# The mLSTM scan's sums of log f made at once and its inter product beside the transposes' copy, and the router's token form a tile ahead

## The chip, the cores and the metric

The kernel runs on one core of a Trainium2 chip. The metric is the device time of one execution in microseconds (us); smaller is better. Before the change the median of three runs is 2750.79 us (2749.36 to 2751.54).

## What is computed

Two layers of a transformer-like block act on 512 tokens of width 1024: 256 context tokens (tiles 0 and 1 of 128 tokens) and 256 latent tokens (tiles 2 and 3). Layer 1, the last, needs an output for the latent tokens only. Each layer has three token mixers (window attention with sinks, differential attention, and a bidirectional mLSTM) merged by gates, and then a mixture of 64 experts with routing by groups, beside a shared expert. The change touches the mLSTM scan and the stage that holds the shared expert and the routing. The scan, for a chunk of 128 tokens, is

```
def step(carry, inp):
    c_st, n_st, m_st = carry
    qc, kc, vc, ic, fc = inp                      # fc = log f, ic = log i
    bcum = jnp.cumsum(fc, axis=-1)
    dmat = jnp.where(tril, bcum[..., :, None] - bcum[..., None, :] + ic[..., None, :], -jnp.inf)
    inter = bcum + m_st[..., None]
    m_t = jnp.maximum(inter, jnp.max(dmat, axis=-1))
    s = jnp.einsum('bhtd,bhsd->bhts', qc, kc) * jnp.exp(dmat - m_t[..., None])
    a_inter = jnp.exp(inter - m_t)
    num = jnp.einsum('bhts,bhse->bhte', s, vc) + a_inter[..., None] * jnp.einsum('bhtd,bhde->bhte', qc, c_st)
    den = jnp.sum(s, axis=-1) + a_inter * jnp.einsum('bhtd,bhd->bht', qc, n_st)
    h_out = num / jnp.maximum(jnp.abs(den), jnp.exp(-m_t))[..., None]
    b_last = bcum[..., -1]
    gsum = b_last[..., None] - bcum + ic
    m_new = jnp.maximum(b_last + m_st, jnp.max(gsum, axis=-1))
    decay = jnp.exp(b_last + m_st - m_new)
    wk = jnp.exp(gsum - m_new[..., None])[..., None] * kc
    c_new = decay[..., None, None] * c_st + jnp.einsum('bhtd,bhte->bhde', wk, vc)
```

run forwards over context and latent chunks and backwards over both, with 4 heads of width 128. The normalizer n_st is kept as a 129th column of the state, since v has a column of ones.

## The kernel before, in words

A layer is a sequence of blocks, in each of which every engine has a program of its own; the engines meet through semaphores, and a block ends when all are done. In each layer the order is: norm, projections, attention A, attention B, the mLSTM scan, merge, and then the experts' part (shared expert with routing, expert blocks, combination). What an engine does next is fixed by the order written in its program; there is no planner around the change, apart from the plan of weight pieces that the experts' stage streams.

**The scan** (`mlstm_stage`, from L1057) has 8 steps u = 0 to 7, alternating between the two directions (d = u % 2): forwards tiles 0, 1, 2, 3 and backwards 1, 0, 3, 2. `outs` are the steps that give an output: all 8 in layer 0, steps 4 to 7 in layer 1. The last two steps (LASTS = 6) update no state. PSUM has 8 banks, four for each direction: b0 to b3 (`banks`).

TensorE's program, for each u: `start(u)` waits until VectorE has updated the state of step u - 2, makes the sums of log f of this tile (L1116 running sum with a triangular matrix, L1117 total with ones) into b2, and the scores q times k (L1120) into b1. Then it waits for VectorE's diagonal matrix DG and broadcasts it over the partitions with a product by ones (L1162) into b0. Then `rest(u - 1)`: it transposes the probabilities of the step before (L1131) into b0, waits for ScalarE's copy of them (L1295), makes the intra products, probabilities times v (L1138), into b2, the inter products, q times the state (L1141), into b0, and, once ScalarE has copied the intra products to NUM (L1301), the state product wk times v (L1151) into b2.

VectorE's program, for each u: `begin(u)` copies the sums from PSUM (L1188), subtracts them from log i (L1189) and multiplies with the identity into DG (L1192). `probabilities(u - 1)` multiplies scores and exponentials (L1219), and makes wk (L1222). `maxima(u)` reduces the broadcast rows (L1200) and computes the small statistics up to L1211. `output(u - 1)` adds the inter products, scaled by AIN, to NUM (L1238, four instructions), and normalizes. `state(u - 1)` updates the state (L1259, four instructions). ScalarE copies, and computes the exponentials `exps(u + 1)` (L1288, L1289).

In layer 0 the first four steps also carry fill work: the modulation's products (`ModFill`, L424), VectorE's addition of the bias (L435), a small transposing product (L443 or L446), and VectorE's `store_cols` (L466) at the head of `output`. TensorE waits for that copy (`wait_cols`) before it goes on to the intra products. Its weights come by SP's queue in two ring buffers.

**The shared expert with routing** (`shared_route_stage`, from L1674). For each of nt tiles (4 in layer 0, 2 in layer 1) TensorE makes the token form (`token_form`, L1863: 8 transposes of the activations), `gate_up` (L1869), `act_t` (L1876, the activation's transposes) and `down` (L1886). ScalarE copies the token form (`token`, L1999 and L2000), from where SP writes it to memory as h_rows (L1766), applies silu (L2006, L2007), copies actT (L2011) and stores the shared result (L2015, L2016). GpSimd makes silu times up (L2042), for which `act_t` waits. Between these lie the steps of the routing: VectorE's top-k chain up to the expert mask, `ranks_in_expert`, `compare` and `reorder` on TensorE, and then `slot_tokens` (L1933): 11 batches in layer 0 and 8 in layer 1, each a product of token numbers with a one-hot that VectorE makes (L1841). There are two buffers of one-hots, so one-hot c waits for the slot product c - 2. After the last of them come `places` (L1921) and VectorE's tables, and with them the block ends and the next begins with GpSimd's gathers of h_rows (L2100).

SP issues the prefetch of 8 (layer 0) expert pieces of 1 MB at the stage's beginning, then the writes of h_rows, each when ScalarE has its copy, and then waits for the last `down` before it issues the remaining pieces (L1759); the following stage streams the others as buffers come free.

## Time and profile before

| quantity | value |
|---|---|
| median of three runs | 2750.79 us |
| profiled execution, its own time | 2749.36 us |
| its span | 2747.5 us |
| scan, layer 0 | 452 to 567.4 us |
| scan, layer 1 | 1917 to 2001.5 us |
| routing, layer 0 | about 876 to 972 us |
| routing, layer 1 | about 2162 to 2214 us |
| TensorE, VectorE, ScalarE, GpSimd busy | 83%, 37%, 23%, 6% of the span |

Times in the profile are counted from the span's start. PE is TensorE's matmuls, PEld its weight loads, DVE VectorE, ACT ScalarE, POOL GpSimd, SP the engine that issues most DMAs. A row of a timeline merges like instructions that follow each other: start, busy us, engine, line, operation, output and input, shape and count, and in brackets how long the engine was idle before and what ended the wait. An f32 matmul has two records. The granted clock is a share of TensorE's full speed (2.4 GHz): 1.00 is the upper level, 0.50 the lower.

### The profile page before, as it was taken

The page shows a single profiled execution, that of the slowest core. Times are in us where ns is not written, and L with a number is a line of the kernel's source. Part 1 is how long each engine was busy: PE and PEld are TensorE (multiplying, and loading weights), DVE is VectorE, ACT ScalarE, POOL GpSimd, SP SyncE. Part 2 cuts the span into 40 slices and gives each one's busy share as a digit, 9 for nine tenths or more (in the row PEclk, how much of TensorE's full clock was granted, in tenths as well). Part 3 has the DMA queues.
Part 4 walks back from the last instruction along what each step waited for, and adds up shares of the span by engine and source line. Part 5 has one row for each costly group of instructions (what it writes and reads, how often), then busy time and mean ns, then how long its engine had stood idle before and what let it go on. Part 6 is the DMA issues. An engine that isn't in the chain of part 4 may idle for free. (4 is left out here: it accounts for less than half of the span.)

```text
span 2747.5 us, 33155 instructions
## 1 busy us (share of the span) xinstructions
PE 2271.8 (83%) x12300; PEld 1385.2 (50%) x12300; DVE 1009.4 (37%) x2126; ACT 629.8 (23%) x1290; POOL 161.7 (6%) x159
## 2 busy tenths in 40 slices
PE   4999886779998879988998519986689879788885
PEld 3887544568876444333333218864567534333332
DVE  3412644663343423111111185135664423122223
ACT  2322343132223111111111014234153311111111
POOL 0000000000000111111111230000000010000000
PEclk7999887879999989999999859997689989999997
DMA  5112453125723178999999572220024669999995
GB/s 240 66 55 111 183 216 124 62 92 206 274 117 135 73 278 349 420 420 418 415 413 410 237 274 95 76 77 1 0 98 180 251 247 384 420 419 419 419 418 220
DMA packets 95778, 639.75 MB, mean 233 GB/s; under 512 B 15168, under 2 KB 15168, under 8 KB 38656
## 3 DMA queue, kind: packets, MB, share of 16 engines
q1 hardware_dynamic: 74160, 578.85, 52.5%
q0 software_dynamic: 21456, 58.75, 5.6%
q8 instruction: 100, 1.64, 0.2%
q14 instruction: 62, 0.51, 0.1%
HBM read 606.57 MB, written 50.36 MB: 239 GB/s over the span
## 5 line engine op out<-in xcount | busy, mean ns | idle before, releaser
L2137 PE MATMUL banks<-weights,gatheredT 128*32 128x512 f32 (+2 forms) x1544 | 297.9, 602 | 29.9 <-DMA weights<-in_wexp 28.3
L2408 PE MATMUL banks<-weights,gatheredT 128*32 128x512 f32 (+1 forms) x1136 | 199.9, 644 | 52.7 <-DMA weights<-in_wexp 46.9
L352 PE MATMUL banks<-weights_r,hT_high 128*128 128x512 f32 (+1 forms) x592 | 228.8, 386 | 0.0
L2137 PEld LDWEIGHTS banks<-weights,gatheredT 128*32 128x32 f32 (+2 forms) x1544 | 103.2, 127 | 213.2 <-issue 209.7
L2160 PE MATMUL banks<-weights,actT 128*32 128x512 f32 (+2 forms) x688 | 152.1, 606 | 9.3 <-DMA more_weights<-in_wexp 5.0
L2408 PEld LDWEIGHTS banks<-weights,gatheredT 128*32 128x32 f32 (+1 forms) x1136 | 57.8, 124 | 174.0 <-issue 174.0
L350 PE MATMUL banks<-hT_high,weights_high_in 128*128 128x512 f32 (+1 forms) x336 | 127.6, 380 | 15.1 <-DVE weights_r L379 15.1
L2232 DVE COPY actT<-banks 128x256 f32<-128x256 f32 x44 | 18.7, 425 | 315.3 <-PE banks L2147 315.3
L379 DVE TENSOR_TENSOR weights_r<-weights,weights_high_in 128x512 fp32r<-128x512 f32 (+1 forms) x128 | 79.5, 658 | 135.4 <-ACT weights_high_in L372 135.4
L352 PEld LDWEIGHTS banks<-weights_r,hT_high 128*128 128x128 f32 x592 | 113.5, 192 | 21.6
L352 PE MATMUL banks<-hT_high,weights_r 128*128 128x512 f32 (+1 forms) x336 | 122.9, 366 | 0.0
L352 PE MATMUL banks<-hT_r,weights_high_in 128*128 128x512 f32 (+1 forms) x336 | 122.7, 365 | 0.0
L350 PE MATMUL banks<-weights_high_merge,hT_high 128*128 128x512 f32 x288 | 114.1, 396 | 4.9 <-DVE weights_r L379 4.9
L352 PE MATMUL banks<-weights_high_merge,hT_r 128*128 128x512 f32 x288 | 116.1, 403 | 0.0
L2042 POOL TENSOR_TENSOR weights<-weights 128x256 f32<-128x256 f32 x6 | 10.4, 1727 | 1534.8 <-ACT weights L2007 1534.8
L2519 DVE COPY actT<-banks 128x256 f32<-128x256 f32 x29 | 12.3, 424 | 240.4 <-PE banks L2419 240.4
L372 ACT ACTIVATE weights_high_merge<-weights 128x512 fp32r<-128x512 f32 x144 | 85.4, 627 | 45.5 <-PE banks L352 16.3
L379 DVE TENSOR_TENSOR weights_r<-weights,weights_high_merge 128x512 fp32r<-128x512 f32 x144 | 92.7, 689 | 7.7 <-ACT weights_high_merge L372 7.6
L352 PE MATMUL banks<-weights_high_in,hT_r 128*128 128x512 f32 (+1 forms) x256 | 93.8, 366 | 0.0
L350 PE MATMUL banks<-weights_high_in,hT_high 128*128 128x512 f32 (+1 forms) x256 | 92.4, 361 | 0.0
L2194 ACT ACTIVATE silu<-banks 128x256 f32<-128x256 f32 x44 | 16.9, 384 | 318.6 <-PE banks L2137 318.6
L594 PE MATMUL banks<-inv_rms_diag_mix,x_resident 128*128 128x128 f32 x128 | 19.2, 324 | 84.7 <-DVE inv_rms_diag_mix L578 84.7
(462 smaller groups left out, 4177.0 us busy)
## 6 DMA issues: line engine op xcount, KB each, us to landing
weights<-in_wexp SPq DMA_DIRECT2D x308, 1024.0 KB, 26.9
weights<-in_wseq SPq DMA_DIRECT2D x44, 2048.0 KB
more_weights<-in_wexp SPq DMA_DIRECT2D x52, 1024.0 KB, 27.0
weights<-in_wseq SPq DMA_DIRECT2D x14, 3072.0 KB
y_rows<-constants SPq DMA_DIRECT2D x4, 5632.0 KB, 25.0
x_resident<-in_wexp SPq DMA_DIRECT2D x12, 1024.0 KB, 27.8
constants<-in_wexp SPq DMA_DIRECT2D x12, 1024.0 KB, 28.0
h_rows<-weights SPq DMA_DIRECT2D x6, 512.0 KB, 4.2
```

The costliest lines, as they stand in the source:

```text
L350: T.matmul(out, lh, rh, start=start, stop=False)
L352: return T.matmul(out, *second, start=False, stop=False), T.matmul(out, *third, start=False, stop=stop)
L372: self.e.A.activation(self.high[:, b, 0:width], w[:, at:at + width], ACT.Copy).then_inc(self.s_high, 1)
L379: self.e.V.tensor_tensor(self.e.ring_low[n % RING][:, at:at + width], w[:, at:at + width], self.high[:, b, 0:width].bitcast(F32), ALU.subt ...
L594: last = T.matmul(PS[:, 2 * i + k // 4, (k % 4) * P:(k % 4) * P + P], e.X[:, t, k * P:k * P + P], dg[:, i], start=True, stop=True)
L2042: G.tensor_tensor(ac[:, i % 2], sl[:, i % 2], up[:, i % 2], ALU.mult).then_inc(s_ac, 1)
L2137: last = T.matmul(PS[at:at + many, 2 + p, :], b.xT[:, p, 4 * c + k, at:at + many], weights(rank, c, k), start=c == k == 0, stop=c == 1 and ...
L2160: last = T.matmul(PS[at:at + many, 4 + j, :], b.acT[:, p, k, at:at + many], weights(rank, 2, 2 * k + j), start=k == 0, stop=k == 1)
L2194: A.activation(b.sl[:, p], PS[:, 2 + p, 0:DE], ACT.Silu).then_inc(s_sl, 1)
L2232: V.tensor_copy(b.acT[:, p].rearrange("p k t -> p (k t)"), PS[:, 6, 0:2 * P]).then_inc(s_at, 1)
L2408: last = T.matmul(PS[at:at + many, 2 + p, :], b.xT[:, p, 4 * c + k, at:at + many], weights(rank, c, k), start=c == k == 0, stop=c == 1 and ...
L2519: V.tensor_copy(b.acT[:, p].rearrange("p k t -> p (k t)"), actT_ps(p)).then_inc(s_at, 1)
```

## The change

In the scan:

- The sums of log f of all tiles and both directions are made by four matmuls ahead of the first step, copied once to CUM, and subtracted from log i once (RI). The two matmuls, the copy and the subtraction of each step go away.
- `begin(u)` is now only the diagonal; it is called for step 0 ahead of the loop, and for u + 1 between `maxima(u)` and `output(u - 1)`.
- The probabilities are transposed into b2 instead of b0. The inter products (L1141) now follow directly, into b0, ahead of the wait for ScalarE's copy, and the intra products come after them into b2.
- ScalarE copies the inter products (not the intra ones) to NUM, with the scale AIN, in four instructions rather than two. VectorE adds the intra products from PSUM with two tensor_tensor of 128x258 rather than four scalar_tensor_tensor of 128x129.
- The state product goes to b0 instead of b2.

In the routing: `token_form(1)` moves from between `compare` and `reorder` to between `gate_up(0)` and `act_t(0)`. From tile 1 on the order is gate_up(i), a slot product, token_form(i + 1) where there is such a tile, a slot product, act_t(i), a slot product, down(i); before, tile 1 had one slot product fewer, and the token form and one slot product stood ahead of gate_up. ScalarE's copies follow the same order.

```diff
+        CUM = e.sb(st, f"c_sums{l}", [P, 2, 2, TT, 4])
+        RI = e.sb(st, f"c_in_less_sum{l}", [P, 2, TT, 4])
...
+        sums = PS[:, 2, 0:16 * TT].rearrange("p (d i t h) -> p d i t h", d=2, i=2, t=TT)
...
             def start(u):
                 d, t = steps[u]
                 b0, b1, b2, b3 = banks(u)
-                tri = e.cst[:, (C_LE if d == 0 else C_GE):(C_LE if d == 0 else C_GE) + P]
                 if u >= 2:
                     pe.wait_ge(s_st, u - 1)
-                T.matmul(PS[:, b2, 0:4], tri, logf[:, t, d], start=True, stop=True)
-                T.matmul(PS[:, b2, 4:8], e.ones, logf[:, t, d], start=True, stop=True).then_inc(s_cum, 1)
                 if u in outs:
                     for h in range(4):
                         last = T.matmul(PS[:, b1, h * P:h * P + P], m.cqT[:, h, t * P:t * P + P],
...
                 if u in outs:
                     o = outs.index(u)
                     pe.wait_ge(s_p, o + 1)
+                    if o >= 2:
+                        pe.wait_ge(s_nd, o - 1)
                     for h in range(4):
-                        last = T.transpose(PS[:, b0, h * P:h * P + P], DM[:, d, h], e.ident)
+                        last = T.transpose(PS[:, b2, h * P:h * P + P], DM[:, d, h], e.ident)
                     last.then_inc(s_tr, 1)
+                    for h in range(4):
+                        last = T.matmul(num_bank(b0, h), m.cqT[:, h, t * P:t * P + P], CC[:, d, h], start=True, stop=True)
+                    last.then_inc(s_ni, 1)
                     if u < fills:
                         e.fill.transpose(pe, b3)
                         e.fill.wait_cols(pe)
                     pe.wait_ge(s_pt, o + 1)
                     for h in range(4):
                         last = T.matmul(num_bank(b2, h), PTT[:, d, h], m.cv[:, t, h], start=True, stop=True)
-                    last.then_inc(s_ni, 1)
-                    for h in range(4):
-                        last = T.matmul(num_bank(b0, h), m.cqT[:, h, t * P:t * P + P], CC[:, d, h], start=True, stop=True)
                     last.then_inc(s_nm, 1)
                 if u >= LASTS:
                     return
...
                     pe.wait_ge(s_ie, o + 1)
                 pe.wait_ge(s_wk, u + 1)
                 for h in range(4):
-                    last = T.matmul(num_bank(b2, h), WK[:, d, h], m.cv[:, t, h], start=True, stop=True)
+                    last = T.matmul(num_bank(b0, h), WK[:, d, h], m.cv[:, t, h], start=True, stop=True)
                 last.then_inc(s_ds, 1)
 
             pe.wait_ge(s_f2, 2)
+            for d in range(2):
+                tri = e.cst[:, (C_LE if d == 0 else C_GE):(C_LE if d == 0 else C_GE) + P]
+                for i, of in enumerate((tri, e.ones)):
+                    last = T.matmul(sums[:, d, i], of, logf[:, :, d], start=True, stop=True)
+            last.then_inc(s_cum, 1)
...
+            dve.wait_ge(s_cum, 1)
+            e.vlink(V.tensor_copy(CUM[:], sums))
+            for d in range(2):
+                last = V.tensor_tensor(RI[:, d], gates[:, :, 2 * d], CUM[:, d, 0], ALU.subtract)
+            e.vlink(last)
+
             def begin(u):
                 d, t = steps[u]
-                z = Z[:, d]
-                dve.wait_ge(s_cum, u + 1)
-                e.vlink(V.tensor_copy(z[:, BCUM:BCUM + 2].rearrange("p a h -> p (a h)"), PS[:, banks(u)[2], 0:8]))
-                e.vlink(V.tensor_tensor(z[:, RR], gates[:, t, 2 * d], z[:, BCUM], ALU.subtract))
                 if u >= 2:
                     dve.wait_ge(s_rbc, u - 1)
-                V.tensor_tensor(DG[:, d], e.bc(e.ident.unsqueeze(1), P, 4, P), e.bc(z[:, RR].unsqueeze(2), P, 4, P),
+                V.tensor_tensor(DG[:, d], e.bc(e.ident.unsqueeze(1), P, 4, P), e.bc(RI[:, d, t].unsqueeze(2), P, 4, P),
                                 ALU.mult).then_inc(s_r, 1)
...
-                for h in range(4):
-                    last = V.scalar_tensor_tensor(num[:, h], num_bank(b0, h), z[:, AIN, h:h + 1], num[:, h],
-                                                  ALU.mult, ALU.add)
+                for i in range(2):
+                    last = V.tensor_tensor(num[:, 2 * i:2 * i + 2], num[:, 2 * i:2 * i + 2], num_pair(b2, i), ALU.add)
...
+            begin(0)
             for u in range(NSTEP + 1):
-                if u < NSTEP:
-                    begin(u)
                 if u >= 1:
                     probabilities(u - 1)
                 if u < NSTEP:
                     maxima(u)
+                if u + 1 < NSTEP:
+                    begin(u + 1)
                 if u >= 1:
                     if u - 1 in outs:
                         output(u - 1)
...
-                    A.activation(PTT[:, u % 2].rearrange("p h t -> p (h t)"), PS[:, banks(u)[0], :], ACT.Copy
+                    A.activation(PTT[:, u % 2].rearrange("p h t -> p (h t)"), PS[:, banks(u)[2], :], ACT.Copy
                                  ).then_inc(s_pt, 1)
                     act.wait_ge(s_ni, outs.index(u) + 1)
                     if u >= 2:
                         act.wait_ge(s_st, u - 1)
-                    for i in range(2):
-                        last = A.activation(NUM[:, u % 2, 2 * i:2 * i + 2], num_pair(banks(u)[2], i), ACT.Copy)
+                    for h in range(4):
+                        last = A.activation(NUM[:, u % 2, h], num_bank(banks(u)[0], h), ACT.Copy, scale=Z[:, u % 2, AIN, h:h + 1])
                     last.then_inc(s_ie, 1)
...
         w = e.chunk_ready(pe, n)
 
         gate_up(0)
+        token_form(1)
         act_t(0)
         ranks_in_expert()
         down(0)
         compare()
-        token_form(1)
         reorder()
         pe.wait_ge(s_phv, 1)
-        gate_up(1)
-        slot_tokens()
-        act_t(1)
-        slot_tokens()
-        down(1)
-        for i in range(2, nt):
-            token_form(i)
+        for i in range(1, nt):
+            gate_up(i)
             slot_tokens()
-            gate_up(i)
+            if i + 1 < nt:
+                token_form(i + 1)
             slot_tokens()
             act_t(i)
             slot_tokens()
 
         token(0)
         silu(0)
+        token(1)
         act_t(0)
         act.wait_ge(s_tp, 1)
         for i in range(0, nt, 2):
             A.activation(posT[0:NE, i * P:i * P + 2 * P], PS[0:NE, pair_bank(i), 256:512], ACT.Copy).then_inc(s_pT, 1)
-        token(1)
         store(0)
         for i in range(1, nt):
-            if i > 1:
-                token(i)
             silu(i)
+            if i + 1 < nt:
+                token(i + 1)
             act_t(i)
             store(i)
         if r.adding:
```

## Rows read from the trace of the kernel before

**Rows 1.** Table by stretch: length, each engine's busy us, granted clock, DMA share, GB/s.

```profile
452.00:567.40 115.40, 80.71 (x404) 56.89 (x404) 71.63 (x235) 21.98 (x67) 0.00 (x0) 0.75 0.15 55
...
890.00:972.00 82.00, 66.66 (x359) 35.91 (x357) 39.02 (x107) 14.81 (x33) 8.27 (x4) 0.88 0.24 98
...
972.00:1560.00 588.00, 529.20 (x2966) 215.03 (x2966) 114.79 (x223) 69.45 (x132) 89.10 (x88) 0.97 0.95 385
...
1917.00:2001.50 84.50, 52.92 (x208) 40.55 (x208) 49.46 (x165) 15.60 (x42) 0.00 (x0) 0.66 0.00 1
```

**Rows 2.** TensorE's waits, first expert stage: line, releaser, us in total, times, longest.

```profile
PE banks L2137 <- DMA weights<-in_wexp: 28.3, 23, 2.4
```

**Rows 3.** Timeline, layer 1, scan step 6: start, us, engine, line, [idle before].

```profile
1965.77 0.59 PE L1116 MATMUL banks<-logf,constants 128*128 128x4 f32 x2 [2.57 <-DVE c_state L1259]
...
1966.65 2.05 PE L1120 MATMUL banks<-ckT,cqT 128*128 128x128 f32 x8
...
1967.29 0.69 DVE L1192 TENSOR_TENSOR diag<-constants,c_stats 128x512 f32<-128x512 f32 x1
...
1968.49 1.92 PE L1162 MATMUL banks<-diag,constants 128*128 128x512 f32 x2
...
1970.20 1.06 PE L1131 MATMUL banks<-constants,decay 128*128 128x128 f32 x4
...
1970.45 0.69 DVE L1200 TENSOR_REDUCE c_stats<-banks 128x4 f32<-128x512 f32 x1 [1.07 <-PE banks L1162]
...
1971.95 2.09 PE L1138 MATMUL banks<-cv,c_probsT 128*128 128x129 f32 x8 [0.69 <-ACT c_probsT L1295]
...
1973.31 0.16 DVE L1211 TENSOR_TENSOR c_stats<-c_stats 128x4 f32<-128x4 f32 x1
...
1973.83 1.93 PE L1141 MATMUL banks<-c_state,cqT 128*128 128x129 f32 x8
...
1974.07 0.66 ACT L1301 ACTIVATE num<-banks 128x258 f32<-128x258 f32 x2 [2.18 <-PE banks L1138]
...
1974.62 1.27 ACT L1288 ACTIVATE decay<-decay,c_stats 128x128 f32<-128x128 f32 x4
...
1975.79 1.13 DVE L1238 SCALAR_TENSOR_TENSOR num<-banks,c_stats,num 128x129 f32<-128x129 f32 x4 [2.33 <-PE banks L1141]
...
1978.17 1.12 DVE L1259 SCALAR_TENSOR_TENSOR c_state<-c_state,c_stats,banks 128x129 f32<-128x129 f32 x4
```

**Rows 4.** Timeline, layer 1, scan step 3, which has no output.

```profile
1939.97 0.38 PE L1116 MATMUL banks<-logf,constants 128*128 128x4 f32 x2 [1.22 <-DVE c_state L1259]
...
1942.01 2.07 PE L1162 MATMUL banks<-diag,constants 128*128 128x512 f32 x2 [1.44 <-DVE diag L1192]
...
1945.62 1.13 DVE L1259 SCALAR_TENSOR_TENSOR c_state<-c_state,c_stats,banks 128x129 f32<-128x129 f32 x4 [0.33 <-PE banks L1151]
```

**Rows 5.** Timeline, layer 0, scan step 2, which carries fill work.

```profile
486.18 0.16 DVE L466 COPY mod_cols<-banks 128x8 f32<-128x8 f32 x1
...
487.38 1.61 PE L1141 MATMUL banks<-c_state,cqT 128*128 128x129 f32 x8
...
492.14 1.13 DVE L1259 SCALAR_TENSOR_TENSOR c_state<-c_state,c_stats,banks 128x129 f32<-128x129 f32 x4 [0.64 <-PE banks L1151]
```

**Rows 6.** Timeline, layer 0, routing: tiles 2 and 3 and the last slots.

```profile
937.99 2.29 DVE L1841 TENSOR_TENSOR moe_rows<-moe_constants,weights 128x2048 f16<-128x2048 f32 x1 [5.06 <-PE banks L1933]
...
938.34 2.52 POOL L2042 TENSOR_TENSOR weights<-weights 128x256 f32<-128x256 f32 x1 [15.36 <-ACT weights L2007]
...
940.91 0.44 PE L1876 MATMUL banks<-constants,weights 128*128 128x128 f32 x2 [2.97 <-POOL weights L2042]
...
946.97 1.04 PE L1863 MATMUL banks<-constants,hT 128*128 128x128 f32 x8
...
966.22 0.94 PE L1933 MATMUL banks<-token_id,moe_rows 128*128 128x1 f16 x32
...
969.15 0.59 PE L1933 MATMUL banks<-token_id,moe_rows 128*128 128x1 f16 x16 [1.99 <-DVE moe_rows L1841]
```

12 lines of the change are left out of this document (6 added, 6 removed).

## The prediction

> **What bounds the kernel now.** I read first the table by stretch [rows 1], then TensorE's waits in the first expert stage [rows 2], then the timeline of the two scans and of the routing. The table has the two scans, the first routing and the first expert stage. In the expert stage (972 to 1560) the DMA queues are 95% busy and TensorE 90%; what TensorE waits for there is weights, 28.3 us in 23 waits [rows 2]. The stage is a stream whose end hangs on when it starts, so whatever is saved before it should survive. In the two scans (452 to 567.4 and 1917 to 2001.5) nothing is full: TensorE 70% and 63%, VectorE 62% and 59%, DMA 15% and 0, the granted clock 0.75 and 0.66, so a mixture of the two levels. They are bound by a chain of hand-overs, 8 steps each. In the routing (890 to 972) TensorE is busy 81% and waits for GpSimd.
>
> **The scan's step as it is** [rows 3], step 6 of layer 1, wholly at the lower level (1.2 GHz). The state is done (t = 0 at 1965.72), TensorE makes the sums of log f (1965.77), the scores (1966.65), and broadcasts the diagonal (1968.49), which VectorE can reduce at 1970.45, t = 4.73. The maxima end at 1973.46, t = 7.74. TensorE meanwhile transposes (1970.20), waits 0.69 for the copy, makes the intra products (1971.95) and then the inter products (1973.83). Only at t = 10.07 (1975.79) can VectorE add the two; state update at 12.45, end at 13.58. VectorE is idle 2.33 before the addition.
>
> **Front of a step.** The two sums matmuls go from it: 0.88 at the lower level [rows 3], some 0.45 at the upper, where one takes 0.38 [rows 4]. The copy, the subtraction and the diagonal's multiply also leave the front. In step 6 the diagonal was ready 0.5 before TensorE got to it (1967.98 against 1968.49), so only the sums count: the reduction comes at t = 0.05 + (1970.45 - 1966.65) = 3.85, against 4.73. In steps without scores (layer 1, steps 0 to 3) TensorE waits 1.44 for the diagonal [rows 4], and there it all counts.
>
> **The diagonal's new place** is between the maxima and the output: 0.61 of VectorE (0.69, less the overlap of neighbours). In step 6 it lies in the 2.33 of idle time; in fast and in fill steps it is paid.
>
> **Middle.** Inter products now follow the transposes at once, beside ScalarE's copy. Transposes at t = 3.6 (0.88 earlier than 4.48), inter at 4.6, intra at 6.5, VectorE may add at 8.6 (the 1.96 from 1973.83 to 1975.79), against 10.07. ScalarE copies NUM with four scaled instructions in place of two (0.66 both). The nearest form is the four exponentials, 1.27 [rows 3], so 0.6 dearer; it starts at 6.6, behind the inter products, and is done at 7.9, under the intra products, which end at 8.4. At the upper level these take half and the copy ends 0.2 after them: a price of 0.2. Without that cover 0.6 a step, 7 in all over 12 steps. The exponentials queued behind it on ScalarE end by 9.4, before VectorE wants them at 11.7.
>
> **The addition.** Four instructions, 1.13, become two of 128x258. No row has this form. Below it lies one 128x129 instruction of these four (0.28 apart, so 0.6 for two), above it a 128x512 one of 0.69, so 1.4 for two. By elements (0.61 per 512) I take 0.75 for both, a gain of 0.4; the ends are gains of 0.5 and -0.25, so +8 over 12 steps at worst.
>
> **State product.** It moves to the inter products' banks and waits for ScalarE's copy as before. In step 6 it ends near 9.7, before VectorE wants it.
>
> **Sum of step 6:** 8.6 + 0.75 + 0.61 + 0.61 + 1.13 = 11.7 against 13.58, a gain of 1.9.
>
> **Sum of layer 1.** The start has four sums matmuls, not two, in front of the first diagonal, a loss of 0.85, all exposed. Step 3 now takes 6.83 (from 1939.97 to the state's end at 1946.75 and a hand-over of 0.05). After: 0.05, then 3.61 from the broadcast to the state update less its 0.33 of idle time, the diagonal 0.61, update 1.13 and hand-over [rows 4], 5.1. Step 2 is alike; I take 1.6 each. Step 4 has scores but no output yet: by whether its scores run at the upper (1.1) or the lower level (2.05), a gain of 0.1 to a loss of 0.6; I take a loss of 0.2. Step 5, at mixed clock, gains 0.4 (front 0.45, addition 0.4, less the exposed diagonal). Step 6 gains 1.9. Step 7 and the tail: 1.4 for the middle and 0.4 for the addition, then once more in the tail, where everything is on the path, 0.7 (the copy's gap) and 0.4; 2.9. In sum **7.4**.
>
> **Sum of layer 0.** Steps 1 to 4 carry fill work for the modulation. There the products wait for VectorE's small copy behind the maxima (486.18), and from there to the state update it is 5.96: intra, inter, fill, state [rows 5]. The inter products leave this stretch (1.6 here, 1.9 wholly at the lower level), the diagonal (0.61) enters it ahead of that copy. Step 1: gain 1.2, less the start's 0.85. Steps 2 and 3: 0.45 at the front and 0.8 each (1.6 less 0.61, and 0.2 for a clock that I don't know). Step 4, with no fill behind: 0.45 and 1.3. Step 5: between 0.15, if its products fall to the lower level, and 1.3; I take 0.75. Step 6: 0.6. Step 7 and the tail 2.9. Sum 0.35 + 2.5 + 1.75 + 0.75 + 0.6 + 2.9 = **8.9**.
>
> **Routing.** Now each tile from the third on has a token form (8 transposes) and a slot product before its gate and up products: 946.97 to 948.25, 1.28 [rows 6]. Then TensorE waits 2.97 for GpSimd's product. The change puts the next tile's token form (1.04) and a second slot product into that wait. Gain 1.28 twice in layer 0. Token form 1 leaves the place before the reordering, where ScalarE's copy is the next to be late: 0 to 1.04, I take 0.55 in layer 0 and 0.8 in layer 1; it goes beneath the wait of tile 0. On ScalarE the two copies of a token form come before actT's, done by 3.0 of 3.5, so hidden; the rows' DMAs on SP are issued earlier and only wait for those copies. One more slot product is done before the end: the last one-hot, 2.29, is then no longer made while TensorE waits (966.22 to 969.15), a further 2.5 in layer 0 and 1.1 in layer 1, where a one-hot is half as long.
> The end of the shared products, which lets SP issue three more weight pieces, comes 3.1 earlier; the routing tables 5.6. The first gather then queues behind more of these pieces, so between 3.1 and 5.6; I take 3.1, since the DMA queues are full from there on. Layer 1 gains 1.9. Routing: **5.0**.
>
> **Sum:** 7.4 + 8.9 + 5.0 = 21.3. Against the profiled execution's own 2749.36 (span 2747.5, 1.86 around it) that is 2728.1; the median is 1.43 higher, so 2729.5.
>
> **Rivals.**
> *A. The one-hots shut GpSimd out.* GpSimd's product takes 2.52 where it meets a one-hot, and ends 0.58 after it: 937.99 + 2.29 = 940.28, against 940.86 [rows 6]. It stood still while VectorE's instruction ran. Now two slot products come back to back, so a second one-hot is ready when the first ends. If GpSimd doesn't get in between, the wait grows by 2.3 for each of tiles 1 to 3 in layer 0 and 1.15 in layer 1. The shared products end 3.8 later than now, the tables 1.3 later; the routing then costs some 2.5 in layer 0 and gains 0.7 in layer 1. Total gain 14.5, 2736. For it: neighbours on VectorE overlap by some 0.08, so the port may never come free. Against it: no row has GpSimd waiting across two one-hots.
> The Trainium skill's page "SBUF — State Buffer", section "Who interferes with whom", says that a VectorE instruction with two SBUF inputs and a GpSimd instruction that reads SBUF exclude each other for a whole instruction, the second to issue waiting. The row above agrees (0.58 after the end). By that rule a later one-hot that issues after GpSimd asked would have to wait for it, which speaks for my forecast; if order of start alone counts, the rival holds.
>
> *B. The routing's gain is hidden.* The stream absorbs it (the pieces are late anyway), and only the scans count: 16.3, 2734.5. For it the DMA's 95% in the stage. Against it: the stream itself starts with the stage.
>
> *C. Slower: the clock.* Place: the scans' steps that run at the upper level now, about half of layer 0's stretch (mean 0.75) and a third of layer 1's (0.66). TensorE is busy 80.7 and 52.9 there; if the finer waits keep it at the lower level throughout, some 40 and 17 us of busy time would double. Half of this is on the chain, so +28, less 21: 2757.5. It decides once more than 42 us of upper-level work falls. Against it: the change shortens TensorE's idle gaps and leaves its work, so more of the upper level is as likely; both scans going up in step 7 would bring 5 more.
>
> *D. No such effect in the scan*, as the additions take 1.4 and fast steps pay copy and diagonal: gain of some 8 in all, 2743.
>
> **How the numbers follow.** Forecast 42%; A 30%; B 10%; D 12%; C 3%; a further gain by clock 3%. The forecast's own range is 2724 to 2734; the whole takes in A, B and the lower part of D: 2722 to 2740. A change under 0.2% (5.5 us) can't be told from none. Faster by more: all but C and the tail of D, 92%; within: 5%; slower: 3%.
>
> **What would show it.** Right: in step 6 of layer 1 the broadcast within 2.0 of the state's end, inter products directly behind the transposes, the addition at t = 8.6 and no idle time longer than 1.2 before it, the step 11.7; scans of some 106 and 77 us. GpSimd's product 2.5 as now; 4.8 would show A. Wrong: an addition of 128x258 above 0.6, VectorE waiting for ScalarE's scaled copy, a mean clock in the scans lower than 0.75 and 0.66, or the gather's start earlier while the expert stage is longer by as much.

## The result, and the profile after

The changed kernel takes 2710.12 us (median of 4 runs, 2707.26 to 2710.48), and the kernel before, beside it, 2751.16. The ratio is 0.9848 with an interval of 0.9831 to 0.9865, a gain of 41 us. The forecast was a gain of 21.3 and 2729.5 us, with a range of 2722 to 2740: the sign was right, the size was half of what came, and the time fell outside the range. The profiled execution took 2707.26 us with a span of 2705.5.

First the table by stretch of the changed kernel, with the columns of [rows 1]: the scan of layer 0, the routing, the first expert stage, the scan of layer 1.

```profile
448.00:547.40 99.40, 70.00 (x380) 49.24 (x380) 66.90 (x206) 26.34 (x82) 0.00 (x0) 0.82 0.17 64
872.00:946.00 74.00, 63.18 (x355) 34.43 (x353) 38.83 (x96) 13.21 (x29) 8.44 (x5) 0.88 0.23 88
946.00:1534.00 588.00, 530.28 (x2966) 215.78 (x2966) 114.84 (x223) 69.51 (x132) 89.23 (x88) 0.97 0.95 387
1893.00:1961.00 68.00, 39.73 (x184) 29.98 (x184) 45.59 (x144) 17.44 (x49) 0.00 (x0) 0.75 0.00 1
```

The scans are 16.0 and 16.5 us shorter than in [rows 1], and their granted clock stands at 0.82 and 0.75 where it was 0.75 and 0.66. TensorE's busy time in layer 1 fell from 52.9 to 39.7 with 24 fewer matmul records; by their rows the sums are worth about 4 of these 13 us, and the rest is the same work at the upper level. The expert stage is 588 us long as before, at the same 95% of the DMA queues: it only starts earlier. (Both windows were set to 588. Measured from the first gather to the stage's last product of the gathered tokens, it is 573.98 before and 573.78 after.)

Now layer 1's step 6 of the changed kernel, to hold against [rows 3]. The state of the step before ends at 1936.48, which is t = 0.

```profile
1936.54 1.16 PE L1121 MATMUL banks<-ckT,cqT 128*128 128x128 f32 x8 [2.42 <-DVE c_state L1268]
...
1937.53 1.63 PE L1170 MATMUL banks<-diag,constants 128*128 128x512 f32 x2
...
1938.96 1.06 PE L1134 MATMUL banks<-constants,decay 128*128 128x128 f32 x4
...
1939.20 0.69 DVE L1210 TENSOR_REDUCE c_stats<-banks 128x4 f32<-128x512 f32 x1 [1.20 <-PE banks L1170]
...
1939.81 1.74 PE L1137 MATMUL banks<-c_state,cqT 128*128 128x129 f32 x8
...
1941.39 1.06 PE L1144 MATMUL banks<-cv,c_probsT 128*128 128x129 f32 x8
...
1941.59 1.15 ACT L1311 ACTIVATE num<-banks,c_stats 128x129 f32<-128x129 f32 x4 [0.94 <-PE banks L1137]
...
1942.14 0.69 DVE L1202 TENSOR_TENSOR diag<-constants,c_in_less_sum 128x512 f32<-128x512 f32 x1
...
1942.79 1.16 PE L1154 MATMUL banks<-cv,wk 128*128 128x129 f32 x8 [0.34 <-ACT num L1311]
1942.84 0.76 DVE L1248 TENSOR_TENSOR num<-num,banks 128x258 f32<-128x258 f32 x2
...
1944.85 1.12 DVE L1268 SCALAR_TENSOR_TENSOR c_state<-c_state,c_stats,banks 128x129 f32<-128x129 f32 x4
```

The order is the one foreseen: scores, broadcast, transposes, inter products right behind them, intra products, and VectorE goes from the maxima over the diagonal to the addition with no idle time. The two additions take 0.76 (0.75 was taken), the four scaled copies 1.15 (1.27 was the nearest row). But the addition begins at t = 6.36, not 8.6, and the step takes 9.48, not 11.7. The reader sees why in the durations of equal work: the scores 1.16 against 2.05, the intra products 1.06 against 2.09. Step 6 of the kernel before ran at the lower level up to its inter products [rows 3], and its granted clock was 0.62 on the mean; its state products, behind them, took 1.24 and so ran at the upper level, which the prediction's "wholly at the lower level" passes over. In the step shown here scores, intra and state products ran at the upper level, the transposes (1.06 in both) and most of the inter products at the lower, and the mean is 0.82.

The routing of the changed kernel, tiles 2 and 3, to hold against [rows 6]:

```profile
913.67 1.88 PE L1879 MATMUL banks<-weights,hT 128*128 128x512 f32 x4
915.39 0.54 PE L1943 MATMUL banks<-token_id,moe_rows 128*128 128x1 f16 x16
...
915.79 1.08 PE L1873 MATMUL banks<-constants,hT 128*128 128x128 f32 x8
...
915.97 7.22 DVE L1851 TENSOR_TENSOR moe_rows<-moe_constants,weights 128x2048 f16<-128x2048 f32 x3 [9.30 <-PE banks L1943]
916.33 2.52 POOL L2048 TENSOR_TENSOR weights<-weights 128x256 f32<-128x256 f32 x1 [14.00 <-ACT weights L2013]
916.70 0.54 PE L1943 MATMUL banks<-token_id,moe_rows 128*128 128x1 f16 x16
...
918.90 0.44 PE L1886 MATMUL banks<-constants,weights 128*128 128x128 f32 x2 [1.65 <-POOL weights L2048]
...
935.42 0.69 PE L1886 MATMUL banks<-constants,weights 128*128 128x128 f32 x2 [2.57 <-POOL weights L2048]
...
942.35 0.94 PE L1943 MATMUL banks<-token_id,moe_rows 128*128 128x1 f16 x32
...
943.23 0.66 PE L1931 MATMUL banks<-expert_of_rank,weights 64*128 64x64 f32 x4
```

The end of the same period in the trace of the kernel before:

```profile
958.71 0.68 PE L1876 MATMUL banks<-constants,weights 128*128 128x128 f32 x2 [2.97 <-POOL weights L2042]
```

The token form lies in the wait for GpSimd. From tile 2 to tile 3 the period is 16.52 (918.90 to 935.42) instead of 17.80 (940.91 to 958.71), which is the 1.28 of the forecast, and nothing waits for a one-hot after the last slot products. GpSimd's product takes 2.52 as before [rows 6], although VectorE makes three one-hots in one go: these three take 7.22 where three single ones take 6.87 less their overlap. It is the later one-hot that gives way: the second of the three lasts 2.81 from start to end, not 2.29.

TensorE's waits in the first expert stage of the changed kernel (what it waited for: us in total, times, longest):

```profile
PE banks L2143 <- DMA weights<-in_wexp: 28.3, 22, 2.3
```

The same 28.3 as in [rows 2], and the same length: what was gained ahead of this stage passed through it.

### The profile page after: what moved, and what is told of

The parts are those of the page before. It is cut to its first block and busy times, and to the rows that moved or that the text cites. A ratio compares the mean times of both kernels' runs of the same rounds, so it can differ in the third digit from the quotient of the medians.

```text
span 2705.5 us, 33022 instructions
## 1 busy us (share of the span) xinstructions
PE 2245.9 (83%) x12252; PEld 1367.1 (51%) x12252; DVE 1002.4 (37%) x2076; ACT 635.9 (24%) x1314; POOL 165.8 (6%) x159
## 5 line engine op out<-in xcount | busy, mean ns | idle before, releaser
L2143 PE MATMUL banks<-weights,gatheredT 128*32 128x512 f32 (+2 forms) x1544 | 299.1, 606 | 30.1 <-DMA weights<-in_wexp 28.3
L372 ACT ACTIVATE weights_high_merge<-weights 128x512 fp32r<-128x512 f32 x144 | 84.4, 625 | 46.4 <-PE banks L352 20.2
```

What stands on the lines that cost most here:

```text
L372: self.e.A.activation(self.high[:, b, 0:width], w[:, at:at + width], ACT.Copy).then_inc(self.s_high, 1)
L2143: last = T.matmul(PS[at:at + many, 2 + p, :], b.xT[:, p, 4 * c + k, at:at + many], weights(rank, c, k), start=c == k == 0, stop=c == 1 and ...
```

## The experiments

**The change in parts.** The first run does the scan part alone, the second the routing part alone; the third only the order of inter and intra products with its copies, additions and banks; the fourth only the sums at once and the diagonal a step ahead.

Scan part alone (against the changed kernel: the routing as before):

```diff
-        for i in range(1, nt):
-            gate_up(i)
+        gate_up(1)
+        slot_tokens()
+        act_t(1)
...
+            token_form(i)
             slot_tokens()
+            gate_up(i)
```

> The scan's change alone, routing as before. Theory of the clock: the changed order takes away idle gaps of TensorE, so it spends more of the scans at the upper level; a gain of 28 to 33 us (2718 to 2723), mean granted clock 0.80 or more in layer 0's scan and 0.73 or more in layer 1's. Theory of the order alone (instructions at the levels that they had before): 16 us (2734.5), mean clock as before, 0.75 and 0.66.

Measured: 2719.58 against 2747.67, ratio 0.9887 (0.987 to 0.9905), by the ratio a gain of 31 (28 by the two medians). The granted clock of its scans was 0.81 and 0.75. Both are what the theory of the clock asked, and not the 16 us of the order alone.

Routing part alone (the scan as before):

```diff
         gate_up(0)
+        token_form(1)
         act_t(0)
...
+        for i in range(1, nt):
             gate_up(i)
             slot_tokens()
+            if i + 1 < nt:
+                token_form(i + 1)
+            slot_tokens()
```

> The routing's change alone, scan as before. If the routing gave what lies between the marks of the two traces, 7 us in layer 0 and 2 in layer 1, the gain is 7 to 10 us (2741 to 2744) and GpSimd's products still take 2.5 us where they meet a one-hot. If part of those 9 came from where the clock happened to be, it is 3 to 5 (2746 to 2748).

Measured: 2735.09, ratio 0.9947 (0.9931 to 0.9963), by the ratio a gain of 14.5 (12.6 by the medians) where the forecast had 5.0; more than either branch of the expectation.

Inter products first, and nothing of the sums:

```diff
-                        last = T.transpose(PS[:, b0, h * P:h * P + P], DM[:, d, h], e.ident)
+                        last = T.transpose(PS[:, b2, h * P:h * P + P], DM[:, d, h], e.ident)
                     last.then_inc(s_tr, 1)
+                    for h in range(4):
+                        last = T.matmul(num_bank(b0, h), m.cqT[:, h, t * P:t * P + P], CC[:, d, h], start=True, stop=True)
```

> Only the inter products beside the copy (with the banks, ScalarE's scaled copy and the two additions); sums of log f and diagonal in each step as before; routing as before. Order alone: the fill steps give 1.6 each, the others 0.7 to 1.1, together 13 to 14 us (2737). Theory of the clock: 17 to 22 us (2729 to 2734) with a higher mean clock in the scans, since the idle time between transposes and products is gone.

Measured: 2730.96, ratio 0.993 (0.9911 to 0.995), in the range of the theory of the clock. But the clock rose in layer 0's scan alone (0.82); in layer 1's it stayed at 0.66.

The sums at once and the diagonal ahead, and the products in the old order:

```diff
-                T.matmul(PS[:, b2, 0:4], tri, logf[:, t, d], start=True, stop=True)
-                T.matmul(PS[:, b2, 4:8], e.ones, logf[:, t, d], start=True, stop=True).then_inc(s_cum, 1)
...
+                if u + 1 < NSTEP:
+                    begin(u + 1)
```

> Only the sums at once and the diagonal a step ahead; transposes, copy, intra and inter products as before; routing as before. Order alone: 3.5 us, nearly all in layer 1 (2747). Theory of the clock: 8 to 14 us (2737 to 2743), with state-only steps of layer 1 at the upper level, since TensorE no longer waits for the diagonal.

Measured: 2737.18, ratio 0.9953 (0.9934 to 0.9971). Layer 1's steps 2 and 3, which have no scores, took 4.01 each at a granted clock of 1.00, as the theory of the clock asked.

What follows. The parts add up within their intervals (31 and 14.5 against 41, and within the scan 19 and 13 against 28 to 31), so no part waits for another. By one trace each, against the first of the kernel before, the order of the products shortens layer 0's scan by 17.1 us and layer 1's by 7.8; sums and diagonal shorten them by 2.2 and 9.0. Both parts, scan and routing, brought about twice or more of what was forecast, so the gain beyond the forecast is no single edit's.

**The changed kernel again, and the kernel before again,** each unchanged, to see what two executions of one program differ by.

> The changed kernel once more, for what untouched stretches do in another execution. If the 4 us by which the part ahead of layer 0's scan was shorter is a matter of the single execution, it lies between 0 and -4 again, and so do layer 1's attention (between 0 and 6 longer) and the combination; the two scans keep to 1 us of 102.5 and 67.9.

> The kernel before, unchanged, for how much the stretches that no edit touches differ between two executions of one program. Clock theory: stretches ahead of the first scan and of layer 1's attention differ by up to 4 and 7 us with their granted clock (0.91 to 0.93, 0.84 to 0.88), the scans' steps keep their lengths within 1 us, the whole within 0.15% of 2749.4. If the scans' steps themselves differ by several us, one trace of each kernel says little on them and the reading of the scans by steps falls.

Measured: 2708.8, ratio 0.9859 (0.9841 to 0.9877), for the changed kernel, and one execution of 2751.08 for the kernel before. In this second trace of the kernel before the two scans read (table by stretch):

```profile
450.00:560.00 110.00, 73.95 (x404) 52.09 (x404) 71.72 (x235) 22.18 (x67) 0.00 (x0) 0.81 0.15 58
1923.00:2003.00 80.00, 52.12 (x208) 39.87 (x208) 48.73 (x161) 12.54 (x38) 0.00 (x0) 0.65 0.00 1
```

From mark to mark layer 0's scan took 112.5 us where the first trace has 118.4, and layer 1's step 6 took 10.88 where [rows 3] has 13.58. The stretches that no edit touches move too: attention and projections of layer 1 took 5.7 longer in this trace, and in others between 0.2 and 7.0. That goes against the part of my expectation that said the steps keep their lengths: one trace of a scan is one draw. So I took the mean over all traces with the same code. The scan as before (4 traces) is 117.0 and 84.1 us, the changed one (3 traces) 102.6 and 67.3: gains of 14.4 and 16.8. From the first one-hot (layer 0) and from the stage's first token form (layer 1) to the first gather it is 61.6 and 50.3 before (7 traces) and 53.6 and 47.6 after (6): gains of 8.0 and 2.7. That sums to 41.9, the whole. One stretch is left out of it: layer 0's from its first token form to the first one-hot is about 35 or about 38 us long in both kernels, and on the mean 2.1 shorter after, mostly by how often each length came.

In the routing the level shows too. From tile 1 to tile 2 the period is 17.87 or 17.88 in all eight traces with the old places of the token forms. With the new order it is 14.82 or 14.83 in five traces and 16.52 in one, the first of the changed kernel. The down products in between, in the kernel before and in the changed kernel again:

```profile
923.03 0.44 PE L1876 MATMUL banks<-constants,weights 128*128 128x128 f32 x2 [2.96 <-POOL weights L2042]
...
923.94 5.40 PE L1886 MATMUL banks<-weights,weights 128*128 128x512 f32 x8
```

```profile
907.50 0.44 PE L1886 MATMUL banks<-constants,weights 128*128 128x128 f32 x2 [1.65 <-POOL weights L2048]
...
908.41 3.70 PE L1896 MATMUL banks<-weights,weights 128*128 128x512 f32 x8
```

Behind a wait of 1.65 they take 3.70 (5.40 in that one trace); behind one of 2.96, or 2.56 with a third slot product, they took 5.40 each time. The wait does not settle it alone: one tile later, behind the same 1.65, they take 5.40 in all six traces. So this tile gains 1.4 by the order and in most traces another 1.7 by the level.

**Time against clock.** Over 52 executions of the kernel before, run beside all these, the time lies between 2733.66 and 2758.29 and follows the mean granted clock of the whole span: a correlation of -0.87 and 1.31 us less for each 0.001 more. They average 2748.7 us at 0.907, the changed kernel's 9 executions 2709.1 at 0.915. On its own line the kernel before would take 2744.3 - 1.31 x 5 = 2737.8 at 0.915. So about 28.7 us of the gain are there at equal clock, and about 11 come with the higher one. This is an estimate by a straight line, since no run fixes the clock, and it reaches past the 52 executions, of which none had more than 0.913. Also, the mean clock of the span rises when stretches of low clock merely get shorter: 40 us less at about 0.7 lift 0.907 to 0.910 with no instruction at another level. With that taken off, some 7 us come with the higher level and not 11. So I give it as 7 to 11.

**Idle time filled.** The clock theory says that part of the gain is TensorE kept at the upper level by shorter idle stretches. Then a product that nobody reads, put into TensorE's idle time of the kernel before, should gain too, though it adds work.

```diff
+            def idle_product(u, cols):
+                pe.wait_ge(s_mx, u + 2)
+                T.matmul(PS[:, banks(u + 1)[0], 0:cols], e.ones, e.cst[:, 0:cols], start=True, stop=True)
...
                 last.then_inc(s_ds, 1)
+                if u >= fills and u + 1 >= fills:
+                    idle_product(u, 512 if u in outs else 256)
```

In the kernel before:

> The kernel before, with one extra product by ones whose result nobody reads, behind each state product of steps 0 to 5 of layer 1's scan (256 columns in steps 0 to 3, 512 in 4 and 5) and of steps 4 and 5 of layer 0's: it fills part of the gap of 1.4 to 2.8 us in which TensorE waits for the state update; no order is changed. Theory of the clock: TensorE stays at the upper level for more of layer 1's scan (mean 0.66 now, 0.8 or more then), and that stretch falls from 84.4 to 74 to 78 us with the order of before. Theory of the order: the stretch stays at 84.4 or grows by up to 3, since the added products only add work.

In the changed kernel:

> The changed kernel with the same extra products. Theory of the clock: layer 1's scan, 67.9 us in the changed kernel at a mean clock of 0.75, comes to 62 to 65 us, the difference to the kernel before with extra products is what the order is worth at one level, 10 to 12 us. Theory of the order: no gain, up to 3 us longer.

Measured: 2745.87 against 2748.0, ratio 0.9984 (0.9968 to 0.9999), and 2707.67, ratio 0.9853 (0.9828 to 0.9877). Layer 1's scan, from mark to mark, in the kernel before with the products, and then in the changed kernel with them:

```profile
1923.30:2002.10 78.80, 52.16 (x220) 37.95 (x220) 49.44 (x165) 15.66 (x42) 0.00 (x0) 0.69 0.00 1
```

```profile
1897.40:1962.50 65.10, 39.42 (x196) 28.06 (x196) 45.43 (x144) 17.68 (x50) 0.00 (x0) 0.81 0.00 1
```

With 12 records more, the kernel before needs 78.8 us where it needed 84.4 and 83.2, and its granted clock there is 0.69 against 0.66 and 0.64. The changed kernel needs 65.1 against 67.9 and 66.4, at 0.81 against 0.75 and 0.78; its last two state steps are 8.77 each. The expectations missed by a little: the kernel before stayed at 0.69, not 0.8, and above the 74 to 78 us; the changed one came to the upper end of its 62 to 65; and the difference between the two is 13.7, not 10 to 12. But the stretch fell where the theory of the order has it stay or grow. So the mechanism exists: work that nobody needs shortens this chain, by the level that the matmuls behind it run at. Over the whole program it is hardly more than the interval shows, since the stretches around the scans vary by as much.

**Idle time filled in the fill steps too,** of the kernel before, with one more product between the small transposing product and the intra products:

```diff
                         e.fill.transpose(pe, b3)
+                        T.matmul(PS[:, b2, :], e.ones, e.cst[:, 0:512], start=True, stop=True)
                         e.fill.wait_cols(pe)
```

> The kernel before with the idle products of the run before_idle_filled and, in layer 0's four fill steps, one more product of 512 columns (its result is overwritten and read by nobody) between the small transposing product and the intra products, where TensorE idles 1.1 us in the first and 1.95 us in the next. Clock theory (what the change gained beyond the forecast is TensorE at the upper level): the fill steps, 13.8 to 14.9 us in before's trace and unchanged in the run before_idle_filled, become 1 to 2 us shorter each, although the product adds work; layer 0's scan is 108 to 112 us, against 118.4 before and 114.4 with idle products behind them alone; ratio 0.995 to 0.998. Rival (the excess is a matter of waits that the new order removes): these steps keep their length or grow by up to 0.8 us each, since the product takes longer than the wait at the lower level; scan 114 to 118 us.

Measured: 2741.58 against 2748.3, ratio 0.9965 (0.9946 to 0.9984). Layer 0's scan took 111.2 us, but its steps 2 to 4 are 12.50, 13.46 and 15.05, and in the kernel before again, without any such product, they are 12.50, 15.05 and 13.46. Each step has two lengths, and which one comes is not settled by the product. For layer 0 this run therefore tells nothing that the repetition doesn't; the whole is ahead of the run with products behind the state alone by less than the two intervals.

**The small copy first.** In the changed kernel's fill steps VectorE made the next diagonal (0.6) ahead of the small copy for which TensorE waits. This run takes the copy first.

```diff
                 if u < NSTEP:
                     maxima(u)
+                if 1 <= u <= fills:
+                    e.fill.store_cols(dve, banks(u - 1)[3])
                 if u + 1 < NSTEP:
                     begin(u + 1)
```

> The changed kernel with VectorE's small copy of the fill work (on which TensorE's intra products wait) ahead of the next step's diagonal instead of behind it. If the diagonal in front of it is what eats the front's gain in layer 0, where the inter products alone gave 17.1 us and all of the change 15.7, each of the fill steps 1 to 4 gives 0.6 and the scan of layer 0 is 2 to 3 us shorter. If something else does (the clock falling in these steps), nothing changes.

Measured: 2702.72, ratio 0.9839 (0.9822 to 0.9857). Layer 0's step 3 begins with the same work in both. The changed kernel:

```profile
492.50 0.67 DVE L466 COPY weights<-banks 2x512 f32<-2x512 f32 x1
...
493.23 1.42 PE L1144 MATMUL banks<-cv,c_probsT 128*128 128x129 f32 x8 [2.02 <-DVE weights L466]
494.57 1.94 PE L424 MATMUL banks<-weights,silu_cond 128*32 128x512 f32 x8
...
496.44 1.60 PE L1154 MATMUL banks<-cv,wk 128*128 128x129 f32 x8
```

And with the small copy first:

```profile
493.35 0.67 DVE L466 COPY weights<-banks 2x512 f32<-2x512 f32 x1
...
494.07 1.16 PE L1144 MATMUL banks<-cv,c_probsT 128*128 128x129 f32 x8 [1.42 <-DVE weights L466]
...
495.16 1.07 PE L424 MATMUL banks<-weights,silu_cond 128*32 128x512 f32 x8
...
496.16 1.16 PE L1154 MATMUL banks<-cv,wk 128*128 128x129 f32 x8
```

TensorE's wait is 0.60 shorter, as the diagonal's length says, but the step is 1.8 shorter (11.74 against 13.55, state's end to state's end; steps 2 and 4 are 0.8 shorter each). The other 1.2 are level: behind the wait of 2.02 the fill products take 1.94, behind the wait of 1.42 they take 1.07. The scan of layer 0 is 99.4 us, 3.2 below the changed kernel's mean, with steps 5 and 6, which no edit touches, 0.9 longer together than in its first trace. The edit moves one instruction and nothing else, and its two effects can be read apart, in the wait and in the products behind it.

**Both additions to the changed kernel,** small copy first and idle products:

> The changed kernel with both additions: VectorE's small copy ahead of the diagonal in the fill steps, and idle products behind the state products from step 4 on in layer 0 and in all steps of layer 1. If the two gains are independent: scan of layer 0 as with the small copy first (99.4) or 1 less, scan of layer 1 as with idle products (65.1) and not 67.8; the whole 1 to 4 us below the small copy alone, ratio 0.9825 to 0.984. If the clock of the stretches around the scans, which differs by several us between executions, takes it back: equal to it, 0.984 to 0.986.

Measured: 2701.09 against 2748.3, ratio 0.982 (0.9791 to 0.985), the lowest of all. The table by stretch of its two scans, mark to mark:

```profile
448.00:544.00 96.00, 65.02 (x385) 45.73 (x384) 67.53 (x210) 29.77 (x87) 0.00 (x0) 0.87 0.17 66
1894.50:1958.80 64.30, 38.64 (x196) 27.29 (x196) 45.39 (x144) 17.50 (x49) 0.00 (x0) 0.85 0.00 1
```

The scans keep both gains, 95.0 and 64.4 us, with a clock of 0.87 and 0.85. But its interval overlaps that of the small copy alone, and the mean of its five executions is 1.6 us lower: that it beats that version isn't shown. Either beats the kernel before. Against the changed kernel run beside it the small copy alone has a mean of 2702.8 to 2708.7, five executions each, but the single times overlap (2699.7 to 2707.3 and 2703.4 to 2712.6).

**A third slot product alone.** One line of the routing part in the kernel before:

```diff
         gate_up(1)
         slot_tokens()
+        slot_tokens()
         act_t(1)
```

> The kernel before with one edit of the routing part: a third slot product for tile 1, back to back with its first, and all else in the old order. From the trace: the last one-hot is no longer made while TensorE waits, so 2.5 us in layer 0 and 1.1 in layer 1 go at the stage's end; TensorE's wait for GpSimd in tile 1 stays within 0.6 of 2.96. Gain 3.6, ratio 0.9987. The rest of the routing part's 14 us would then be the token form ahead (1.3 twice, 0.55 and 0.8) and the clock. Rival: the second one-hot pushes GpSimd's product of tile 1 back by 2.3 us, so that layer 0 gains nothing: ratio 0.9996.

Measured: 2747.86 against 2748.3; ratio 0.9988 (0.9967 to 1.001), which agrees with 3.6 us and is no proof of it. The trace says more. TensorE in tile 1 and at the end of layer 0's routing:

```profile
918.30 0.94 PE L1933 MATMUL banks<-token_id,moe_rows 128*128 128x1 f16 x32
921.81 0.44 PE L1876 MATMUL banks<-constants,weights 128*128 128x128 f32 x2 [2.56 <-POOL weights L2043]
...
964.97 0.94 PE L1933 MATMUL banks<-token_id,moe_rows 128*128 128x1 f16 x32
965.84 0.66 PE L1921 MATMUL banks<-expert_of_rank,weights 64*128 64x64 f32 x4
```

Two slot products back to back leave GpSimd's product where it was: the wait is 2.56, and with the 0.41 of the second slot product that is the 2.97 of [rows 6]. At the end the places follow the last slot products at once, where [rows 6] has a wait of 1.99 for the last one-hot. The stretch is 3.0 us shorter (2.5 was forecast).

## Why the prediction was wrong, point by point

The mechanisms of the order were right and the sum was not. The step that failed is the pricing of TensorE's work at the levels that the one trace before shows, with nothing in the sum for a change of level; beside it two terms were too small. The scans' terms against the mean of all traces with the same code (4 before, 3 after):

| stretch | forecast, us | measured, us |
|---|---|---|
| layer 0, up to the first state's end | 0.35 | 2.3 |
| layer 0, steps 2 to 4 | 4.25 | 3.3 |
| layer 0, steps 5 and 6 | 1.35 | 3.8 |
| layer 0, step 7 and tail | 2.9 | 5.1 |
| layer 1, up to the first state's end | -0.85 | -0.7 |
| layer 1, steps 2 and 3 | 3.2 | 5.5 |
| layer 1, step 4 | -0.2 | 1.5 |
| layer 1, steps 5 and 6 | 2.3 | 3.0 |
| layer 1, step 7 and tail | 2.9 | 7.5 |

Layer 1's step 4 was to lose 0.2 by its scores; it takes 8.1 to 8.8 before, at a granted clock of 0.62 to 0.79, and 6.8 to 7.3 after, at 0.76 to 0.87. By the forecast's steps:

*Front of a step: right in kind.* The sums are gone from it, the broadcast begins at t = 1.05 in layer 1's step 6 (within 2.0 was asked). Layer 1's step 2 takes 5.01 (5.1 was forecast), mostly at the lower level (granted clock 0.62). But its step 3, priced alike, takes 4.01 at 1.00, and in the second trace both do. The price of the start was put at 0.85; layer 1's first state ends 1.0 later after the mark than in the first trace, and 0.6 later (16.88 against 16.24) than in the three others, whose clock there was the same 0.50.

*Middle and addition: right in order and price.* Inter products behind the transposes, intra products beside the scaled copy, the additions 0.76. The state products wait up to 0.34 for ScalarE's fourth scaled copy, where the forecast had 0.2. It costs nothing here: they end at 1943.95, and VectorE comes to the state update at 1944.85.

*The diagonal's new place: half right.* In layer 1 it lies in idle time, as foreseen. In the fill steps it was priced at 0.61; it cost 1.8 in step 3 and 0.8 in steps 2 and 4 of layer 0, by the level of the products behind the longer wait. In layer 0's step 3, 13.46 is the shortest that the old order had in any trace (in the one with idle products) and 13.55 the shortest of the changed kernel: at its best the old order was as good there, until the copy was put first.

*The sizes of steps 5 and 6: the first wrong term.* Layer 0's steps 5 and 6 were put at 0.75 and 0.6 and layer 1's step 5 at 0.4. Where such a step has its later products at the upper level, it is 10.9 before (layer 0's step 6 in the first trace, layer 1's in the second) and 8.77 after (layer 0's step 6 in the first trace, its step 5 in the second), so 2.1 each: the reduction comes at t = 2.11 instead of 4.05, and from there to the state's end VectorE never waits. The forecast had reckoned with a front of 0.45, because it took the scores and the broadcast as fast in both. In the trace before they were not, even in a step whose products are otherwise at the upper level. TensorE and the start of the reduction, layer 0's step 6 of the kernel before, state's end at 534.66:

```profile
534.72 0.38 PE L1116 MATMUL banks<-logf,constants 128*128 128x4 f32 x2 [2.58 <-DVE c_state L1259]
...
535.18 1.78 PE L1120 MATMUL banks<-ckT,cqT 128*128 128x128 f32 x8
...
536.75 1.92 PE L1162 MATMUL banks<-diag,constants 128*128 128x512 f32 x2
...
539.98 1.16 PE L1138 MATMUL banks<-cv,c_probsT 128*128 128x129 f32 x8 [0.69 <-ACT c_probsT L1295]
```

And the changed kernel with idle products, layer 1's step 6, state's end at 1937.90:

```profile
1937.95 1.16 PE L1125 MATMUL banks<-ckT,cqT 128*128 128x128 f32 x8 [2.17 <-DVE c_state L1274]
1938.94 1.02 PE L1176 MATMUL banks<-diag,constants 128*128 128x512 f32 x2
```

Behind 2.58 us of idle time the level drops within the scores here, behind 2.17 it holds. It does not always: behind the next wait of 2.17, at 1946.72 in the same trace, it drops within the scores as well.

So part of the 2.1 is level and not order. In the run with idle products in the fill steps too, layer 1's step 6 of the kernel before ran at a granted clock of 1.00, from 1969.01 to 1978.76:

```profile
1969.53 1.14 PE L1124 MATMUL banks<-ckT,cqT 128*128 128x128 f32 x8
...
1970.92 1.13 PE L1169 MATMUL banks<-diag,constants 128*128 128x512 f32 x2 [0.25 <-DVE diag L1199]
...
1972.18 0.68 DVE L1207 TENSOR_REDUCE c_stats<-banks 128x4 f32<-128x512 f32 x1
```

That is 9.75 against 8.77, with the reduction at t = 3.17. At the upper level throughout, the order is worth 1.0 in such a step, not far from the forecast's 0.6, and the other 1.1 are the level of scores and broadcast.

*The routing's backlog: the second wrong term.* The tables' gain was worked out as 5.6 in layer 0 and cut to 3.1, on the argument that the gathers would queue behind weight pieces. From the first gather's issue to TensorE's first product it is 8.91 us before and 9.19 after, and 9.0 on the mean of all traces of either order, so nothing was held back: 2.5 us lost by a choice that no row supported. The parts themselves were right in kind: 1.28 for a tile without a change of level, and 3.0 for the last one-hot.

*The clock: the third and largest, and the step that failed.* It had 3% as "a further gain" of 5 us, and 3% for the opposite sign (C), on the ground that more of the upper level is "as likely". Of the gain of about 40, some 7 to 11 us come with the higher mean clock. In layer 1's step 7 and tail, from the last state's end, the kernel before takes 22.5 us, and 18.3 with idle products behind the steps; the changed kernel takes 15.1. So of the 7.4 at least 4.2 are level, and at most 3.2 are the change (2.9 was forecast): at most, since the granted clock is 0.78 in the 18.3 and 0.89 in the 15.1. In layer 0 the kernel before with idle products takes 18.2 and the changed kernel 16.6, both at 0.79, which leaves 1.6 for the change. In the routing of layer 1 the last down products take 5.40 in the trace before and 3.70 in the routing part's own. But they take 3.70 with the scan part alone too, where their order is the old one, and 4.91 in the changed kernel's first trace: this part of the clock comes and goes, whatever the kernel.

In sum: with the shortest length that each step had in any trace, those with idle products included, the change is worth 19.3 us in the scans (16.3 were forecast) and some 9 in the routing (5.0), together 28; the line of time against clock gives 28.7 to 33. Both are rough, and that they come out near each other is no proof. Against the forecast's 21.3 the largest parts of the missing 7 are the steps 5 and 6 (about 4, part of it the level of the scores) and the backlog (2.5); single steps differ both ways, as layer 0's step 3, which gains nothing (1.25 was forecast). The rest of the 41, some 8 to 13, I put down to the level at which TensorE's products ran, for which the sum had nothing.

*The rivals.* A (the one-hots shut GpSimd out) is refuted by the product's 2.52. The Trainium skill's page "SBUF — State Buffer", section "Who interferes with whom", has the later to issue wait for the earlier, and the trace agrees: the one-hots gave way, 7.22 for three. B (the gain is hidden in the stream) is refuted by the same 28.3 us of waits and by the routing part's own 14.5. C has the wrong sign. D is refuted by the additions at 0.76.

What stays open: why the same program takes one or the other length for the same fill step (12.50 to 15.05), and how much of the 7 to 11 us by the line the change causes and how much merely went with it. The best chain tried still has a clock of 0.85 to 0.87 in the scans.

## What to carry to other kernels

In a latency-bound chain a wait that is taken from TensorE can pay twice where the granted clock of the stretch shows a mixture of the two levels: the wait itself, and the products behind it at the upper level. So look up in the trace which waits the slow products stand behind, and price both cases; here that was 0.6 against 1.8 for one small copy's place. Make no allowance for a backlog that no row shows, and take two traces of the same kernel before reading single steps.

## What the runs showed of the hardware that was not expected

- Executions of one program on one core differ by 25 us in 2750 (0.9%), and the time goes with the mean granted clock, 0.900 to 0.913, with 1.31 us for each 0.001.
- The same products behind a wait of 2.02 us ran at the lower level and behind one of 1.42 at the upper. Behind 1.67 us both were seen (in step 2 of layer 0 with the same code, which took 13.03 in one trace and 11.46 in another), so no sharp bound is told from these.
- Work that nobody reads shortened layer 1's scan by 5 us in the kernel before (78.8 against 84.4 and 83.2) and by about 2 in the changed one.
- GpSimd's product got in between two back-to-back VectorE instructions of 2.29 us in each of the three tiles of layer 0 where it met them, and took the same 2.52 us as beside a single one.
